# Attention loop of a hybrid trunk step: the order of high and low weight parts, an exponential, and two page gathers

## The chip, the cores and the metric

One Trainium2 chip, 8 cores. Each core runs the same program on its own inputs, with no traffic between cores. The time is device microseconds from start to end of the slowest core, and the figure compared is the median of several runs.

## The reference, cut to what matters

One layer of a decoder trunk on a prompt of 528 positions (16 learned ones ahead) and on 8 single-token samples, each with 4,096 cached positions in pages of 128:

```python
h = x @ w_in                       # q latent, kv latent, rope key, retention q k v gate, two branch gates ga, gb
A = mla(...)                       # low-rank attention, causal; for samples over 32 cached pages as well
B = retention(...)                 # decayed recurrence, group norm, swish gate from rg
m = sigmoid(ga) * (A @ w_attn_out) + sigmoid(gb) * (B @ w_ret_out)
x = LN1(alpha * x + m @ w_o)
x = LN2(alpha * x + conv_ffn(x))   # 22 tiles of 128 hidden columns
```

It returns both outputs, the latent and rope rows, the retention states and the convolution states.

## The kernel before, in words

**Tiling.** Each core owns 64 prompt positions (with two ahead of them, for the convolution) and one sample: 67 columns. It recomputes keys and values of all 530 positions itself. Weights come from HBM in slabs of 128 x 2048 float32 (1 MB). SP issues all slab loads in one order (`SLABS`), each when the slab before it in the same place of SBUF has been used (`slab_load`, L551). So the time of an issue follows TensorE.

**High and low parts.** Many products are made of float32r parts. ScalarE copies a value with rounding (the high part), VectorE subtracts it from the value (the low part), and TensorE adds three products. For the mixer's weights this goes by half slabs, "mix parts" of 128 x 1024: `mix_high(i)` (L801, ScalarE, to one of four buffers, `WHI`), `mix_lower(i)` (L1155, VectorE, over the slab itself) and `mix_part(i)` (L1697, L1698 with the high part, L1701 with the low part, TensorE). Parts 0 to 3 are those of the slabs `ga00` and `ga01` of the first gate.

**Order of the work.** Every engine's program is written out by hand; engines wait for each other's named steps (`wait`, `after`). Ahead of the attention loop TensorE makes the retention gate's projection (`rg`, L1520), spreads the rope parts of the queries (L1594, L1597), and turns the rope pages (L1648). ScalarE makes the tanh of `rg` (L783, with a table load ahead of it), copies the high rope parts of the queries (L786) and keeps the rope pages (L790). VectorE makes the swish from the tanh (L1141), then the low rope parts (L1144). L1597 writes the bank that the swish reads; the first scores wait for L1144.

**The attention loop** has 8 passes (`for h in range(HEADS)`). In passes 0 to 4 a unit of 128 rows (16 in the first) of prompt scores is made (`scores`, L1659), VectorE adds the mask (L1166) and takes the maximum (L1169), ScalarE makes the exponential (L857), VectorE the reciprocal (L1175) and the probabilities (L1177); TensorE turns the probabilities one pass later (L1605). In each pass TensorE also turns two tiles of cached pages (L1613) through one PSUM bank: ScalarE copies the first out (`pages_kept`, L836), VectorE the second (L1189), and the next turn waits for the copy. Every second pass the pages are scored (L1625) and summed (L1638, L1642). Between them stands one mix part.

**Page gathers.** POOL issues the gather of the rope pages (L621) and four gathers of 8 page tiles each (L629, 1 MB each, indirect). Gathers 0 and 1 go out at once; gather 2 waits until the slab `uq`, lent a place in the pages' buffer, has been used, gather 3 the same for `rg0` (`LENT`). Pages of gather 2 are first turned in pass 4, those of gather 3 in pass 6.

The lines on VectorE's side of the loop:

```python
for h in range(HEADS):
    if h < UNITS:
        scores(h)
        probs(h)
    mix_lower(h + 1)
    j = 2 * h + 1
    dve.wait_ge(pe_done, after(pe_done, f"pages turned {j}"))
```

Of the kernel before, what the change touches and what calls it, by code (L numbers as in the profile page):

```python
# [25 lines left out]
ACT = mybir.ActivationFunctionType  # L26
# [6 lines left out]
P = 128  # L33
# [16 lines left out]
UNITS = PAIRS + 1  # L50
# [134 lines left out]
class Steps:  # L185
# [16 lines left out]
    def after(self, sem, name):  # L202

        if self.known is None:
            return 1
        engine, n = self.known[name]
        assert engine == sem.name, (name, engine)
        return n


def build(nc, io, known):
# [4 lines left out]
    with ctx:  # L216
# [86 lines left out]
        SG, GT = put([P, RH, NO]), put([P, RH, NO])  # L303
# [171 lines left out]
        def bank4(b, n=4, w=NO, stride=None):  # L475

            stride = stride or (NW if w == NO else w)
            return PS[:, b, 0:n * stride].rearrange("p (a c) -> p a c", a=n)[:, :, 0:w]
# [128 lines left out]
        @block.gpsimd  # L607
        def _(pool):
            latent_rows = io["cache_c"].rearrange("n (q r) c -> (n q) (r c)", q=16)
            rope_rows = io["cache_r"].rearrange("n (q r) c -> (n q) (r c)", q=4)  # L610

            pool.wait_ge(pe_done, after(pe_done, f"x turned {NT - 1}"))
            nc.gpsimd.memset(LASTQ[:], 0.0).then_inc(pool_done, at(pool_done, "quarters cleared"))
            pool.wait_ge(pe_done, after(pe_done, "used k1"))
            for tail in (QNW[:, 3 * NO:], QNOW[:, 4 * NO:], RQW[:, RH * NO:], OLATW[:, 2 * HEADS * NO:],
                         CTX[:, :, CA:].bitcast(F32), CTL[:, :, CA:].bitcast(F32)):
                nc.gpsimd.memset(tail, 0.0)
            nc.gpsimd.memset(QS[:], 0.0).then_inc(pool_done, at(pool_done, "surplus columns"))

            pool.wait_ge(dve_done, after(dve_done, "page rows"))  # L620
            nc.gpsimd.indirect_dma_start(  # L621
                out=PGR[:].rearrange("p r c -> p (r c)"), out_offset=None, in_=rope_rows,
                in_offset=bass.IndirectOffsetOnAxis(ap=IDX[:, 5:6], axis=0)).then_inc(s_rpage, 16)
            for j in range(4):
                for name in LENT:

                    if LENT[name] == j:
                        pool.wait_ge(pe_done, after(pe_done, f"used {name}"))
                nc.gpsimd.indirect_dma_start(  # L629
                    out=PGC[:, 8 * j:8 * j + 8, :].rearrange("p r c -> p (r c)"), out_offset=None, in_=latent_rows,  # L630
                    in_offset=bass.IndirectOffsetOnAxis(ap=IDX[:, 1 + j:2 + j], axis=0)).then_inc(s_page[j], 16)

        @block.scalar
        def _(act):
# [144 lines left out]
            for dst, src in absorbed_parts(QH):  # L779
                i = A.activation(dst, src, ACT.Copy)  # L780
            i.then_inc(act_done, at(act_done, "q absorbed high"))
            act.wait_ge(pe_done, after(pe_done, "rg"))
            A.activation(GT[:], bank4(5), ACT.Tanh, scale=0.5).then_inc(act_done, at(act_done, "rg tanh"))  # L783
            act.wait_ge(pe_done, after(pe_done, "q rope by head"))
            for dst, src in rope_parts(slice(0, P)):
                i = A.activation(dst, src, ACT.Copy)  # L786
            i.then_inc(act_done, at(act_done, "q rope high"))

            act.wait_ge(pe_done, after(pe_done, "rope pages turned"))
            A.activation(RPT[:].rearrange("p a c -> p (a c)").rearrange("p (b c) -> p b c", b=2), PS[:, 2:4, :], ACT.Copy  # L790
                         ).then_inc(act_done, at(act_done, "rope pages by feature"))

            def mix_high(i):

                name = MIX_SLABS[i // 2]
                landed(act, name)
                if i >= 4:
                    act.wait_ge(pe_done, after(pe_done, f"mix part {i - 4}"))
                elif i == 0:
                    act.wait_ge(pe_done, after(pe_done, "used rq1"))  # L800
                A.activation(WHI[i % 4][:], slab(name)[:, SLAB // 2 * (i % 2):SLAB // 2 * (i % 2 + 1)], ACT.Copy  # L801
                             ).then_inc(act_done, at(act_done, f"mix high {i}"))

            def gate(name):

# [33 lines left out]
            def page_scores_kept(g):  # L839
# [1 line left out]
                if g >= 2:  # L841
                    act.wait_ge(pe_done, after(pe_done, f"pages summed {g - 2}"))
                A.activation(SCT[:, g % 2, :], bank(7, 2 * P, 2 * P), ACT.Copy).then_inc(act_done, at(act_done, f"page scores kept {g}"))

            for i in range(2):
                mix_high(i)

            for h in range(HEADS):
                if h and h % 2 == 0:
# [105 lines left out]
        def _(dve):  # L955
# [224 lines left out]
            for h in range(HEADS):  # L1180
                if h < UNITS:
                    scores(h)
                    probs(h)
                mix_lower(h + 1)
                j = 2 * h + 1
                dve.wait_ge(pe_done, after(pe_done, f"pages turned {j}"))
                if j >= 4:
                    dve.wait_ge(pe_done, after(pe_done, f"pages scored {j // 4 - 1}"))
                V.tensor_copy(CPT[:, j % 4, :, :].rearrange("p a c -> p (a c)"), bank(6, 512)).then_inc(*step(f"pages by feature {j}"))  # L1189
# [843 lines left out]
```

## Time and profile before

| | us |
|---|---|
| median of 3 runs | 363.42 (362.74 to 363.79) |
| the profiled execution | 363.4 |
| its span on core 1, the slowest | 361.6 |
| the other cores' spans | 357.3 to 361.0 |
| TensorE busy on core 1 | 329.9 (91%) |
| VectorE, ScalarE busy | 201.7, 141.3 |

The span runs from the first to the last instruction of a core; the profiled execution's own time holds 1.8 us more. All times of views are from the span's start of the core named. Page and views are of core 1 unless another core is named. A row of the timeline tells start, duration, engine, line, operation, destination<-sources and shape, and in brackets how long the engine stood idle before and what ended it. The views are read in this order: the page's chain, the cores, the chain in order of time, the timeline of the engines that wait for each other, the DMA queues, and windows with the granted clock.

### The profile page before, as it was taken

Reading aid. Unit: us, or ns where it says so; the run is one execution under the profiler, and the core shown is the slowest. Engines: PE = TensorE matmul, PEld = TensorE weight load, DVE = VectorE, ACT = ScalarE, POOL = GpSimd, SP = SyncE. Lnnn points to the kernel's source line nnn. Section 1 sums busy time; section 2 is a strip of 40 time slices with the busy share of each in tenths; the row PEclk is TensorE's granted clock in tenths of the full one; section 3 lists DMA queues with packets and bytes.
Section 4 is the critical chain, followed back from the end, with each engine's and each line's share of the span. In section 5 each row is a group of like instructions: output and inputs, shape, how many; then the busy total and the mean of one; then the engine's idle time right before and its main releaser. Section 6 shows DMA issues by size and latency. Waiting matters only on the chain.

```text
span 361.6 us, 5863 instructions; the slowest of 8 cores (357.3 to 361.6 us)
## 1 busy us (share of the span) xinstructions
PE 329.9 (91%) x2354; PEld 274.8 (76%) x2354; DVE 201.7 (56%) x432; ACT 141.3 (39%) x269; POOL 6.7 (2%) x17
## 2 busy tenths in 40 slices
PE   0698999999999889889999989959999999999992
PEld 0597886899999668657668556549998888998881
DVE  1899652654333577633860378854545455555455
ACT  1664365333024655643262436434123322323321
POOL 0000000001201000000000000000000000000000
PEclk9999999999999999999998999978999999999999
DMA  7999300530999741232664079999999999995001
GB/s 200 317 246 345 118 3 13 221 116 2 278 319 340 289 132 41 112 130 101 204 241 166 2 242 299 348 302 351 338 338 346 338 346 337 334 347 226 0 2 35
DMA packets 12232, 76.51 MB, mean 212 GB/s; under 512 B 1794, under 2 KB 2434, under 8 KB 3629
## 3 DMA queue, kind: packets, MB, share of 16 engines
q1 hardware_dynamic: 11191, 71.08, 58.3%
q0 software_dynamic: 720, 4.72, 4.1%
q10 hardware_dynamic: 294, 0.33, 0.4%
q8 instruction: 19, 0.31, 0.3%
q14 instruction: 8, 0.07, 0.1%
HBM read 75.34 MB, written 0.79 MB: 211 GB/s over the span
## 4 chain that ended last, share of the span: by engine, by line
PE 76%; DVE 12%; DMA 6%; ACT 2%; issue 2%; DVEq 0%; ACTq 0%
PE PS L1890 23%; PE PS L1432 13%; PE PS L1901 8%; DMA sb<-w_all 4%; PE PS L1520 4%; PE PS L1697 4%; PE PS L1701 4%; PE PS L1698 3%; PE PS L1672 3%; DMA sb<-x_rows 2%; PE PS L1613 2%; PE PS L1779 2%; PE PS L1724 1%; PE PS L1625 1%; DVE sb L1189 1%
## 5 line engine op out<-in xcount | busy, mean ns | idle before, releaser
L1890 PEld LDWEIGHTS PS<-sb,sb 128*128 128x128 f32 x704 | 84.5, 197 | 4.0 <-ACT sb L926 1.4
L1890 PE MATMUL PS<-sb,sb 128*128 128x112 f32 x704 | 84.5, 280 | 1.3 <-DVE sb L1316 1.3
L1432 PE MATMUL PS<-sb,sb 128*128 128x266 f32 (+3 forms) x312 | 48.5, 314 | 1.1 <-DVE sb L1011 1.1
L1432 PEld LDWEIGHTS PS<-sb,sb 128*128 128x128 f32 x312 | 43.8, 189 | 5.5 <-issue 2.5
L1346 DVE TENSOR_TENSOR sb<-sb,sb 128x1024 fp32r<-128x1024 f32 x22 | 27.0, 1225 | 27.7 <-ACT sb L934 27.7
L1155 DVE TENSOR_TENSOR sb<-sb,sb 128x1024 fp32r<-128x1024 f32 x32 | 38.3, 1218 | 3.8 <-ACT sb L801 3.6
L801 ACT ACTIVATE sb<-sb 128x1024 fp32r<-128x1024 f32 x32 | 32.9, 1053 | 8.2 <-PE PS L1701 4.0
L1901 PE MATMUL PS<-sb,sb 128*67 128x512 f32 x132 | 35.1, 404 | 0.0
L934 ACT ACTIVATE sb<-sb 128x1024 fp32r<-128x1024 f32 x22 | 23.2, 1057 | 25.2 <-PE PS L1901 25.2
L1697 PE MATMUL PS<-sb,sb 128*67 128x512 f32 x64 | 26.3, 411 | 1.3 <-DVE sb L1250 1.3
L1520 PE MATMUL PS<-sb,sb 128*128 128x112 f32 x224 | 25.8, 275 | 0.0
L1520 PEld LDWEIGHTS PS<-sb,sb 128*128 128x128 f32 x224 | 25.3, 192 | 0.1
L944 ACT ACTIVATE sb<-PS 128x67 f32<-128x67 f32 x22 | 5.0, 228 | 52.1 <-PE PS L1890 52.1
L1698 PE MATMUL PS<-sb,sb 128*67 128x512 f32 x64 | 25.1, 392 | 0.0
L1901 PEld LDWEIGHTS PS<-sb,sb 128*67 128x67 f32 x132 | 17.3, 138 | 8.6
L1701 PE MATMUL PS<-sb,sb 128*67 128x512 f32 x64 | 20.0, 394 | 0.0
L1324 DVE TENSOR_SCALAR sb<-sb,sb 128x67 f32<-128x67 f32 x22 | 7.0, 317 | 21.2 <-ACT sb L944 21.2
L1400 PE MATMUL PS<-sb,sb 128*128 128x128 f32 (+1 forms) x40 | 6.6, 321 | 11.2 <-DVE sb L978 11.2
L1448 PE MATMUL PS<-sb,sb 128*128 128x288 f32 (+1 forms) x72 | 15.1, 376 | 1.5 <-ACT sb L668 1.1
L1448 PEld LDWEIGHTS PS<-sb,sb 128*128 128x128 f32 x72 | 13.0, 227 | 3.4 <-ACT sb L668 1.5
L740 ACT ACTIVATE sb<-PS 64x2 f32<-64x2 f32 (+2 forms) x18 | 7.0, 386 | 20.7 <-PE PS L1432 17.3
L1400 PEld LDWEIGHTS PS<-sb,sb 128*128 128x128 f32 (+1 forms) x40 | 5.6, 172 | 11.7 <-issue 10.5
(236 smaller groups left out, 404.1 us busy)
## 6 DMA issues: line engine op xcount, KB each, us to landing
sb<-w_all SPq DMA_DIRECT2D x50, 1024.0 KB, 17.3
sb<-w_own SPq DMA_DIRECT2D x10, 1024.0 KB, 16.4
sb<-x_rows SPq DMA_DIRECT2D x4, 512.0 KB, 10.4
sb<-consts SPq DMA_DIRECT2D x1, 1959.0 KB, 29.7
sb<-w_c SPq DMA_DIRECT2D x1, 1152.0 KB, 11.5
sb<-w_ukv SPq DMA_DIRECT2D x1, 1024.0 KB, 31.2
sb<-state SPq DMA_DIRECT2D x1, 256.0 KB, 5.7
state_s_out<-sb SPq DMA_DIRECT2D x1, 256.0 KB, 5.6
```

Of the source, the lines that this page charges most:

```text
L801: A.activation(WHI[i % 4][:], slab(name)[:, SLAB // 2 * (i % 2):SLAB // 2 * (i % 2 + 1)], ACT.Copy).then_inc(act_done, at(act_done, f"mix ...
L934: A.activation(WOH[:, f % 3, :], out_rows(f), ACT.Copy).then_inc(act_done, at(act_done, f"out high {f}"))
L1155: V.tensor_tensor(mix_low[name][:, part], slab(name)[:, part], WHI[i % 4][:].bitcast(F32), ALU.subtract).then_inc(*step(f"mix low {i}"))
L1346: V.tensor_tensor(WOL[:, f % 3, :], out_rows(f), WOH[:, f % 3, :].bitcast(F32), ALU.subtract).then_inc(*step(f"out low {f}"))
L1432: i = T.matmul(out, x, w, start=k == 0 and n == 0, stop=k == KT - 1 and n == 2)
L1448: i = T.matmul(out, (XH, XL)[xp][:, k, tcols(t)], w_parts(k)[wp], start=n == 0 and k == 0, stop=n == 2 and k == KT - 1)
L1520: i = T.matmul(bank(b, NW, NW * m), w(k), cols, start=k == 0, stop=k == nk - 1)
L1697: T.matmul(out, xs[0][:, k0 + kk, :], high[:, 512 * kk:512 * kk + 512], start=first and kk == 0, stop=False, skip_group_check=summed)
L1698: T.matmul(out, xs[1][:, k0 + kk, :], high[:, 512 * kk:512 * kk + 512], start=False, stop=False, skip_group_check=summed)
L1701: m = T.matmul(out, xs[0][:, k0 + kk, :], low[:, 512 * kk:512 * kk + 512], start=False, stop=last and kk == 1, skip_group_check=summed)
L1890: i = T.matmul(bank(b, n, NW * m), block_of(f, 8 * m + k), X2W[:, NO * k:NO * k + n], start=k == 0, stop=k == KT - 1)
L1901: i = T.matmul(bank(4 + j, D // 2, 0, NO), h[:, f % 4, :], w, start=f == 0 and n == 0, stop=f == FT - 1 and n == 2)
```

## The change

Four places, in three engines' programs:

- POOL: gather 2 waits, besides, until the slab `ga00` has landed, and gather 3 until `ga01` has.
- ScalarE: `mix_high(0)` and `mix_high(1)` move from just ahead of the loop to just behind the high parts of the absorbed queries, ahead of the tanh, the high rope parts and the rope pages.
- VectorE: in passes 0 to 4 `mix_lower(h + 1)` moves between `scores` and `probs`. The page copy stays last in the pass.

```diff
--- before.py
+++ after.py
@@ -626,6 +626,8 @@
 
                     if LENT[name] == j:
                         pool.wait_ge(pe_done, after(pe_done, f"used {name}"))
+                if j >= 2:
+                    landed(pool, f"ga0{j - 2}")
                 nc.gpsimd.indirect_dma_start(
                     out=PGC[:, 8 * j:8 * j + 8, :].rearrange("p r c -> p (r c)"), out_offset=None, in_=latent_rows,
                     in_offset=bass.IndirectOffsetOnAxis(ap=IDX[:, 1 + j:2 + j], axis=0)).then_inc(s_page[j], 16)
@@ -779,16 +781,6 @@
             for dst, src in absorbed_parts(QH):
                 i = A.activation(dst, src, ACT.Copy)
             i.then_inc(act_done, at(act_done, "q absorbed high"))
-            act.wait_ge(pe_done, after(pe_done, "rg"))
-            A.activation(GT[:], bank4(5), ACT.Tanh, scale=0.5).then_inc(act_done, at(act_done, "rg tanh"))
-            act.wait_ge(pe_done, after(pe_done, "q rope by head"))
-            for dst, src in rope_parts(slice(0, P)):
-                i = A.activation(dst, src, ACT.Copy)
-            i.then_inc(act_done, at(act_done, "q rope high"))
-
-            act.wait_ge(pe_done, after(pe_done, "rope pages turned"))
-            A.activation(RPT[:].rearrange("p a c -> p (a c)").rearrange("p (b c) -> p b c", b=2), PS[:, 2:4, :], ACT.Copy
-                         ).then_inc(act_done, at(act_done, "rope pages by feature"))
 
             def mix_high(i):
 
@@ -800,6 +792,19 @@
                     act.wait_ge(pe_done, after(pe_done, "used rq1"))
                 A.activation(WHI[i % 4][:], slab(name)[:, SLAB // 2 * (i % 2):SLAB // 2 * (i % 2 + 1)], ACT.Copy
                              ).then_inc(act_done, at(act_done, f"mix high {i}"))
+
+            for i in range(2):
+                mix_high(i)
+            act.wait_ge(pe_done, after(pe_done, "rg"))
+            A.activation(GT[:], bank4(5), ACT.Tanh, scale=0.5).then_inc(act_done, at(act_done, "rg tanh"))
+            act.wait_ge(pe_done, after(pe_done, "q rope by head"))
+            for dst, src in rope_parts(slice(0, P)):
+                i = A.activation(dst, src, ACT.Copy)
+            i.then_inc(act_done, at(act_done, "q rope high"))
+
+            act.wait_ge(pe_done, after(pe_done, "rope pages turned"))
+            A.activation(RPT[:].rearrange("p a c -> p (a c)").rearrange("p (b c) -> p b c", b=2), PS[:, 2:4, :], ACT.Copy
+                         ).then_inc(act_done, at(act_done, "rope pages by feature"))
 
             def gate(name):
 
@@ -841,9 +846,6 @@
                 if g >= 2:
                     act.wait_ge(pe_done, after(pe_done, f"pages summed {g - 2}"))
                 A.activation(SCT[:, g % 2, :], bank(7, 2 * P, 2 * P), ACT.Copy).then_inc(act_done, at(act_done, f"page scores kept {g}"))
-
-            for i in range(2):
-                mix_high(i)
 
             for h in range(HEADS):
                 if h and h % 2 == 0:
@@ -1180,8 +1182,9 @@
             for h in range(HEADS):
                 if h < UNITS:
                     scores(h)
+                mix_lower(h + 1)
+                if h < UNITS:
                     probs(h)
-                mix_lower(h + 1)
                 j = 2 * h + 1
                 dve.wait_ge(pe_done, after(pe_done, f"pages turned {j}"))
                 if j >= 4:
```

ScalarE's order ahead of the loop, first before, then in the change. `sb_153` is the slab `ga00`, `sb_107` and `sb_108` the first two high buffers, `sb_88` the tanh of the gate, `sb_73` the rope parts of the queries, `sb_114` the rope pages, `sb_126` pages by feature:

```order
L780 ACTIVATE sb_76<-sb_95 128x512
L783 ACT_TABLE_LOAD
L783 ACTIVATE sb_88<-PS 128x268
L786 ACTIVATE sb_73<-PS 128x2x4
L786 ACTIVATE sb_73<-PS 128x2x128
L786 ACTIVATE sb_73<-PS 128x2x4
L786 ACTIVATE sb_73<-PS 128x2x128
L790 ACTIVATE sb_114<-PS 128x1024
L801 ACTIVATE sb_107<-sb_153 128x1024
L801 ACTIVATE sb_108<-sb_153 128x1024
L836 ACTIVATE sb_126<-PS 128x512
```

```order
L782 ACTIVATE sb_76<-sb_95 128x512
L793 ACTIVATE sb_107<-sb_153 128x1024
L793 ACTIVATE sb_108<-sb_153 128x1024
L799 ACT_TABLE_LOAD
L799 ACTIVATE sb_88<-PS 128x268
L802 ACTIVATE sb_73<-PS 128x2x4
L802 ACTIVATE sb_73<-PS 128x2x128
L802 ACTIVATE sb_73<-PS 128x2x4
L802 ACTIVATE sb_73<-PS 128x2x128
L806 ACTIVATE sb_114<-PS 128x1024
L841 ACTIVATE sb_126<-PS 128x512
```

The two high parts moved up by seven instructions, and the table load now stands behind them, just ahead of the tanh.

VectorE's order in pass 1 (rows of mask, maximum, reciprocal, probabilities, low part, page copy), first before, then in the change. `sb_112` is the scores' buffer, `sb_169` a low part:

```order
L1166 TENSOR_TENSOR sb_112<-PS,sb_50 128x532
L1169 TENSOR_REDUCE sb_58<-sb_112 128x1
L1175 RECIPROCAL sb_58<-sb_58 128x1
L1177 TENSOR_SCALAR sb_112<-sb_112,sb_58 128x532
L1155 TENSOR_TENSOR sb_169<-sb_152,sb_109 128x1024
L1189 COPY sb_126<-PS 128x512
```

```order
L1168 TENSOR_TENSOR sb_112<-PS,sb_50 128x532
L1171 TENSOR_REDUCE sb_58<-sb_112 128x1
L1157 TENSOR_TENSOR sb_169<-sb_152,sb_109 128x1024
L1177 RECIPROCAL sb_58<-sb_58 128x1
L1179 TENSOR_SCALAR sb_112<-sb_112,sb_58 128x532
L1192 COPY sb_126<-PS 128x512
```

The low part now stands ahead of the reciprocal, which waits for the exponential; the copy is last in both.

## Rows read from the trace of the kernel before

**Rows 1.** The page, part 4: the chain that ended last, by engine

```profile
PE 76%; DVE 12%; DMA 6%; ACT 2%; issue 2%; DVEq 0%; ACTq 0%
```

**Rows 2.** Cores: span, mean granted TensorE clock

```profile
core 1: 361.6 us, clock 0.983
```

**Rows 3.** Chain in order of time, core 1: start us, us, what

```profile
105.32 15.46 DMA sb<-w_all
...
126.09 1.13 DVE sb L1155
```

**Rows 4.** Timeline, TensorE, core 1: start us, us, instruction, [idle before <-releaser]

```profile
120.64 1.88 PE L1659 MATMUL PS<-sb,sb 128*16 128x266 f32 x14 [1.02 <-DVE sb L1147]
...
124.53 1.97 PE L1659 MATMUL PS<-sb,sb 128*128 128x266 f32 x14
127.88 0.66 PE L1613 MATMUL PS<-sb,sb 128*128 128x128 f32 x4 [1.39 <-DVE sb L1189]
...
144.47 1.07 PE L1625 MATMUL PS<-sb,sb 128*32 128x256 f32 x16 [0.45 <-DVE sb L1189]
...
150.00 0.66 PE L1613 MATMUL PS<-sb,sb 128*128 128x128 f32 x4 [0.66 <-DVE sb L1189]
```

**Rows 5.** Timeline, ScalarE and VectorE, core 1, then the tanh of core 0

```profile
112.55 1.28 ACT L783 ACT_TABLE_LOAD   x1
...
117.39 0.39 ACT L783 ACTIVATE sb<-PS 128x268 f32<-128x268 f32 x1 [3.56 <-PE PS L1520]
...
118.31 0.80 ACT L786 ACTIVATE sb<-PS 128x8 fp32r<-128x8 f32 x4 [0.53 <-PE PS L1594]
...
119.14 0.93 DVE L1144 TENSOR_TENSOR sb<-PS,sb 64x8 fp32r<-64x8 f32 x4 [0.89 <-ACT sb L786]
...
120.80 2.01 ACT L801 ACTIVATE sb<-sb 128x1024 fp32r<-128x1024 f32 x2
...
123.04 0.69 DVE L1166 TENSOR_TENSOR sb<-PS,sb 16x532 f32<-16x532 f32 x1
...
125.42 0.15 DVE L1175 RECIPROCAL sb<-sb 16x1 f32<-16x1 f32 x1 [0.96 <-ACT sb L857]
...
116.01 0.39 ACT L783 ACTIVATE sb<-PS 128x268 f32<-128x268 f32 x1 [3.56 <-PE PS L1520]
```

**Rows 6.** DMA queues: core 1 86:105.32, 105.32:113.32; core 0 86:103.94; gathers, whole span

```profile
q1 hardware_dynamic: 408, 3.06, 49.4%
q0 software_dynamic: 229, 1.22, 23.2%
...
q0 software_dynamic: 198, 1.43, 52.8%
q1 hardware_dynamic: 202, 1.24, 46.6%
...
sb<-w_all SPq DMA_DIRECT2D x1, 1024.0 KB, 15.5
...
q1 hardware_dynamic: 486, 3.59, 59.1%
q0 software_dynamic: 275, 1.56, 29.1%
...
sb<-cache_c,sb POOLq DMA_INDIRECT x4, 15.4
```

**Rows 7.** Windows (last three columns: PEclk, DMA share, GB/s); then timeline, TensorE

```profile
196.00:199.00 3.00, 3.00 (x8) 2.02 (x6) 0.00 (x0) 0.29 (x1) 0.00 (x0) 0.50 0.00 0
...
240.50:247.00 6.50, 5.86 (x27) 5.89 (x28) 1.86 (x5) 1.42 (x3) 0.00 (x0) 0.50 1.00 263
...
195.72 4.31 PE L1672 MATMUL PS<-sb,sb 128*128 128x264 f32 x10
...
200.51 2.58 PE L1672 MATMUL PS<-sb,sb 128*128 128x264 f32 x10
...
239.17 0.71 PE L1860 MATMUL PS<-sb,sb 67*128 67x67 f32 x8 [2.46 <-DVE sb L1310]
```

More of the change, by code:

```diff
@@ L781, in _, with mix_high @@
             i.then_inc(act_done, at(act_done, "q absorbed high"))
+            def mix_high(i):
+                name = MIX_SLABS[i // 2]
+                landed(act, name)
+                if i >= 4:
+                    act.wait_ge(pe_done, after(pe_done, f"mix part {i - 4}"))
+                elif i == 0:
+                    act.wait_ge(pe_done, after(pe_done, "used rq1"))
+                A.activation(WHI[i % 4][:], slab(name)[:, SLAB // 2 * (i % 2):SLAB // 2 * (i % 2 + 1)], ACT.Copy
+                             ).then_inc(act_done, at(act_done, f"mix high {i}"))
+            for i in range(2):
+                mix_high(i)
             act.wait_ge(pe_done, after(pe_done, "rg"))
@@ L791, in _ @@
                          ).then_inc(act_done, at(act_done, "rope pages by feature"))
[L793 to L802, printed above, removed]
             def gate(name):
```

## The prediction

> **What bounds the kernel now.** I read the page first. The chain that ended last is three quarters TensorE, with a DMA part of 6% [rows 1], so a gain must come from a place where TensorE stands still or from that DMA. The list of cores comes next: the profiled core, core 1, is the slowest, with 361.6 us and a mean clock of 0.983 [rows 2]. The run around it took 363.4 us, so 1.8 us lie around the span, and the median of the three runs shown is 363.42: sums are made against 363.4. About 0.3%, 1.1 us, is what a measurement of this kernel can tell from no change.
>
> The chain in order of time then shows the two things that the change touches [rows 3]: 15.46 us in which the slab `ga00` is on its way, and, on VectorE, a low part (1.13 us) just ahead of the page copy that TensorE waits for. The timeline of TensorE gives the size of the waits at the attention loop [rows 4]: 1.02 us ahead of the first scores, 1.39 us in pass 0, 0.45 us ahead of the page scores of pass 4 (they wait for the copy of pass 3) and 0.66 us in pass 4. Passes 5 to 7 have waits of the same kind, which the change leaves alone. For the rest of the loop TensorE works and sets the pace, so these waits are all that can be won there. The timeline of ScalarE and VectorE says how the waits come about [rows 5], the DMA queues when `ga00` can land [rows 6], and the windows with the granted clock what a pause of TensorE can cost afterwards [rows 7].
>
> **The low part while the exponential runs.** In pass 0 the mask starts at 123.04 and TensorE resumes at 127.88, 4.84 us later; 0.96 us of that VectorE idles for the exponential [rows 4, 5]. Now the low part fills this hole, so the path is 4.84 - 0.96 = 3.88 us. With the mask right behind the scores (120.64 + 1.88 = 122.52), the copy would free TensorE at 126.4, and TensorE itself is ready at 124.53 + 1.97 = 126.50. The wait of 1.39 us goes whole. In pass 3 the wait of 0.45 us shrinks by the part that isn't the start of that operation itself, which I take as 0.24 us: 0.2 won. In pass 4 the exponential itself comes late, and its end still leads to the copy, but 1.2 us of low part no longer lie between; the copy then waits for TensorE's own transposes, and I take 0.45 of the 0.66 us. Passes 5 to 7 have no exponential and keep their order. Passes 1 and 2 have no wait to lose. Sum: 1.39 + 0.2 + 0.45, rounded to 2.05 us, with 1.4 (pass 0 alone) and 2.5 us (all three waits whole) as ends.
>
> **The first two high parts ahead of the tanh.** ScalarE works in order. Behind the two high parts (2.01 us together) now stand the table load (1.28 us) and the tanh of the retention gate [rows 5]; behind the tanh stand the rope parts of the queries, the swish on VectorE, the spread of the queries on TensorE (it takes the bank that the swish reads), the rope pages and the first scores. The tanh ran at 117.39. It keeps that time only if `ga00` has landed 3.3 us earlier, by 114.1.
>
> When does it land? Four slabs (4.19 MB), the mask and the rope gather with two page gathers (2.62 MB) were issued ahead. On core 1 the slab queue had moved 3.06 MB and the gather queue 1.22 MB when `ga00` was issued at 105.32 [rows 6]. So 1.17 and 1.40 MB were left ahead of it or beside it, and with its own 1.05 MB that makes 3.62 MB; the queues moved 2.67 MB in the next 8 us, 0.334 MB per us. Without the third gather the slab is there after 10.8 us, at 116.2, instead of 120.8. That is 2.1 us too late for the tanh. ScalarE gives back up to 0.53 us, since the rope parts had waited that long for TensorE behind the tanh [rows 5]. So the first scores come 1.6 to 2.1 us late; I take 1.9. On core 0 it is otherwise: 0.63 and 1.06 MB were left at 103.94, 2.74 MB with the slab, 8.2 us, so it lands at 112.2, and its tanh (116.01) is not touched. Core 0 is one of the cores that lead, though, and the run ends with the last. Ends of this term: 0 (core 0's case everywhere) and 2.6 us (the slab lands 0.5 us later and nothing is given back).
>
> **The held gathers.** POOL has nothing behind them. Gather 2 now starts at 116.2 instead of 108.24, gather 3 when `ga01` lands, which itself comes sooner than now. A gather takes 15.4 us to land in the middle [rows 6], so even at that both are in before 140. Pages of gather 2 are first turned in pass 4, after 144 [rows 4]. SP waits for neither of them. Price 0; if that cover were gone, pass 4 would wait for the gather. `gb00` is issued when mix part 1 is done, as before. The second slab landed late only for ScalarE's third high part, which ran behind the exponential anyway: 0.
>
> **What a pause does to the clock.** TensorE's pause ahead of the first scores grows from 1.02 us to nearly 3 us, and the pause is now in two parts: some 2 us ahead of the spread of the queries, then eight transposes, then again nearly 1 us. One place of this kernel looks like that: ahead of the layer norm's transposes TensorE idles 2.46 us, then turns for 0.71 us and idles again, and behind it the granted clock is 0.50 for at least 6.5 us [rows 7], the lower level, 1.2 GHz. Ten matmuls that take 2.58 us at a clock of 1.00 took 4.31 us at 0.50, in a shorter such stretch at 196 us [rows 7]: 1.7 us lost. Today the clock stays at 1.00 through the first scores. With the longer pause I expect it to drop there once. The loss depends on how much of the stretch falls on work and how much on the rest of the pause: from 0 to 1.7 us for a short stretch, and 3.3 us (half of 6.5) for a long one. I take 0.9, half of the short one, as some of it must lie over the pause.
>
> The Trainium skill (TensorE: Matmul & The Clock Gate, Part 1: The HAM clock gate) says of this gate that "the default state is throttled, and activity releases the throttle", which speaks against any change that lets TensorE idle longer. By this rule the sum holds the 0.9 us; by the rows around the first scores as they are today, it wouldn't.
>
> **Sum.** 1.9 (late scores) - 2.05 (waits of the loop) + 0.9 (clock) = +0.75 us: 363.4 + 0.8 = 364.2 us. That is +0.2%, a time that a measurement can hardly tell from no change. Behind the loop TensorE sets the pace to the end, so what is lost or won at 163 us is lost or won at the end.
>
> **Rivals.**
> - *The clock holds.* Late scores and shorter waits, no drop: 363.4 - 0.15 = 363.3 us. For it: today a pause of 1.02 us with the same transposes passes without a drop, and the pause of 1.39 us a few us later disappears. Against it: the layer norm's pause.
> - *The slab is in time on all cores.* Then the whole 2.05 us are won and the clock has no reason to drop: 361.3 us. For it: core 0, where the sum above has room to spare. Against it: 3.62 MB ahead on core 1 at 0.334 MB per us; it would have to land 2.1 us before that. It decides at a landing of 114.1 on the cores that end last.
> - *Slower: the clock stays down as long as at the layer norm.* A place, the first scores; a price, 3.3 us in place of 0.9: 363.4 - 0.15 + 3.3 = 366.5 us. It decides when the first half-speed stretch is itself broken by the second part of the pause, so that full speed comes back only after another. Against it: behind the pause there is dense work, and the stretch at 196 us was short.
> - *The hold does nothing for the slab.* If `ga00` still lands at 120.8, the tanh comes 6.7 us late, 6.4 with what ScalarE gives back: 363.4 + 6.4 - 2.05 + 0.9 = 368.7 us. Against it: from 113.3 to 120.8 the slab's queue shared the engines with the gathers, and nothing else was there to share with.
>
> The Trainium skill (DMA: Bandwidth & Descriptors, Queues, rings and completion order) has each DMA engine take turns between the queues that hold work. By that rule the last rival is out, and a rule that served one queue first would give its 368.7 us.
>
> **How the numbers follow.** The forecast has a chance of 0.48, with a range of its own from 363.3 to 365.3; the clock holds 0.22; in time everywhere 0.17; long drop 0.10; no help from the hold 0.03. Faster by over 0.3% means under 362.3: the third case and 0.05 of the lower tails, 0.22. Slower means over 364.5: the last two and four tenths of the forecast, 0.13 + 0.19 = 0.32. The rest, 0.46, is within 0.3%. The range 361.5 to 366.0 leaves out half of the case in time everywhere, and most of the two slower ones, under 0.2 together.
>
> **What would show it.** On core 1: `ga00` landing near 116.2; the high parts (L793) right behind, the table load, the tanh (L799) near 119.5; the first scores near 122.5 with an idle time ahead of them and ahead of the spread of the queries; the granted clock at 0.50 in a stretch that begins between 120 and 124; the wait of the page transposes in pass 0 gone; a reciprocal (L1177) that no longer waits for the exponential; core 0 gaining 1.5 us or more. The prediction is wrong if the tanh on the last cores keeps its distance to the end of the gate's matmuls, if the clock stays at 1.00 there, or if the waits in passes 0, 3 and 4 stay.

## The result and the profile after

The changed kernel takes 364.64 us (median of 19 runs), the kernel before 363.46 us in 20 runs beside them. The ratio is 1.0034, with a 95% interval of 1.0021 to 1.0046: slower by 0.34%, 1.2 us. Executions over 1.5% longer than the fastest of their kernel, with a lower granted clock on some cores, are left out of every median and ratio (one of the changed kernel, at 398.0 us). The forecast was 364.2, +0.75 us. The time lies inside the range, and the three effects that it was added up from are all there. But two of them, the late scores and the loop, came out larger than forecast, and the third did so on two cores. That the total is near is in part luck, since the two errors have opposite signs.

The page's chain by engine, now of core 2:

```profile
PE 83%; DVE 9%; DMA 5%; ACT 1%; issue 1%; DVEq 0%; ACTq 0%
```

Against [rows 1] VectorE has lost 3 points and the DMA one: in the loop's first passes the low part is off the chain, the slab is not. The cores of this execution (365.6 us):

```profile
core 0: 362.1 us, clock 0.978
core 1: 357.2 us, clock 0.988
core 2: 363.8 us, clock 0.979
core 3: 359.0 us, clock 0.983
core 4: 359.2 us, clock 0.983
core 5: 362.4 us, clock 0.978
core 6: 363.5 us, clock 0.979
core 7: 358.4 us, clock 0.983
```

Four cores end at 362.1 to 363.8 with a clock of 0.978 or 0.979, four at 357.2 to 359.2. Before, all eight lay within 4.3 us; now it is 6.6. The change helped one half and hurt the other, and the slowest core is the time.

ScalarE, then TensorE, on core 2, one of the slow half:

```profile
118.47 2.00 ACT L793 ACTIVATE sb<-sb 128x1024 fp32r<-128x1024 f32 x2 [5.58 <-DMA sb<-w_all]
120.49 1.28 ACT L799 ACT_TABLE_LOAD   x1
121.79 0.39 ACT L799 ACTIVATE sb<-PS 128x268 f32<-128x268 f32 x1
...
117.76 1.08 PE L1597 MATMUL PS<-sb,sb 128*128 128x268 f32 x4
122.70 0.39 PE L1600 MATMUL PS<-sb,sb 128*128 128x8 f32 x2 [3.86 <-DVE sb L1143]
122.95 1.92 PE L1651 MATMUL PS<-sb,sb 128*128 128x128 f32 x8
124.52 2.82 PE L1662 MATMUL PS<-sb,sb 128*16 128x266 f32 x14
```

The slab, the two high parts, the table load and the tanh are now one chain. The gate's matmuls are done at 117.93, the tanh comes at 121.79, 3.86 us later, and TensorE waits 3.86 us for the swish (L1143). Then eight transposes take 1.92 us, where they take 1.07 at full clock, and the first scores 2.82, where they took 1.88 [rows 4]. The same on core 1, one of the fast half:

```profile
114.47 2.00 ACT L793 ACTIVATE sb<-sb 128x1024 fp32r<-128x1024 f32 x2 [2.68 <-DMA sb<-w_all]
...
117.79 0.39 ACT L799 ACTIVATE sb<-PS 128x268 f32<-128x268 f32 x1
...
118.70 0.39 PE L1600 MATMUL PS<-sb,sb 128*128 128x8 f32 x2 [1.17 <-DVE sb L1143]
118.95 1.07 PE L1651 MATMUL PS<-sb,sb 128*128 128x128 f32 x8
120.41 1.88 PE L1662 MATMUL PS<-sb,sb 128*16 128x266 f32 x14 [0.40 <-DVE sb L1149]
```

Its slab is there 4 us sooner, its tanh 1.2 us late (the gate's matmuls end at 116.62), and the clock full. Windows of core 2 show the drop (last three columns: PEclk, DMA share, GB/s), then the whole stretch on core 0 and on core 1:

```profile
120.00:124.00 4.00, 1.30 (x7) 1.30 (x8) 1.50 (x7) 2.84 (x7) 0.16 (x1) 0.87 0.90 326
124.00:127.00 3.00, 3.00 (x18) 2.22 (x17) 1.20 (x2) 1.02 (x1) 1.08 (x1) 0.60 0.67 273
...
110.00:135.00 25.00, 21.45 (x145) 18.43 (x145) 11.42 (x26) 12.53 (x25) 1.88 (x2) 0.86 0.60 211
...
110.00:135.00 25.00, 23.44 (x188) 19.76 (x187) 15.10 (x31) 13.93 (x31) 2.37 (x2) 1.00 0.62 216
```

A mean of 0.86 over 25 us is (1 - 0.86) x 25 x 2 = 7 us at the lower level, 1.2 GHz. Cores 0 and 5 have this long drop; cores 2 and 6 have 0.93, 3.5 us. Before the change the same stretch was at 1.00 on all eight cores.

TensorE's waits on core 2, in the loop:

```profile
152.04 0.66 PE L1616 MATMUL PS<-sb,sb 128*128 128x128 f32 x4 [0.24 <-DVE sb L1192]
...
155.39 1.07 PE L1628 MATMUL PS<-sb,sb 128*32 128x256 f32 x16 [0.33 <-DVE sb L1192]
...
160.51 0.66 PE L1616 MATMUL PS<-sb,sb 128*128 128x128 f32 x4 [0.78 <-DVE sb L1192]
...
163.86 1.07 PE L1628 MATMUL PS<-sb,sb 128*32 128x256 f32 x16 [0.88 <-DVE sb L1192]
```

These four are all that is left. The waits of passes 0 and 3 [rows 4] are gone, that of pass 4 fell from 0.66 to 0.24, and passes 5 to 7 are as before. A wait in pass 1 is gone too; it stood on core 1 before the change:

```profile
132.88 1.07 PE L1625 MATMUL PS<-sb,sb 128*32 128x256 f32 x16 [0.24 <-issue]
```

### The profile page after: what moved, and what is told of

The parts are those of the page before. It is cut to its first block, busy times and chain, and to the rows that moved or that the text cites. A ratio compares the mean times of both kernels' runs of the same rounds, so it can differ in the third digit from the quotient of the medians.

```text
span 363.8 us, 5865 instructions; the slowest of 8 cores (357.2 to 363.8 us)
## 1 busy us (share of the span) xinstructions
PE 332.4 (91%) x2354; PEld 277.1 (76%) x2354; DVE 201.6 (55%) x432; ACT 141.1 (39%) x269; POOL 6.7 (2%) x17
## 4 chain that ended last, share of the span: by engine, by line
PE 83%; DVE 9%; DMA 5%; ACT 1%; issue 1%; DVEq 0%; ACTq 0%
PE PS L1893 22%; PE PS L1435 13%; PE PS L1904 8%; PE PS L1523 4%; PE PS L1700 4%; PE PS L1704 4%; PE PS L1701 4%; DMA sb<-w_all 4%; PE PS L1675 3%; PE PS L1662 3%; PE PS L1616 2%; PE PS L1451 2%; DMA sb<-x_rows 2%; PE PS L1782 2%; PE PS L1727 1%; PE PS L1403 1%
## 5 line engine op out<-in xcount | busy, mean ns | idle before, releaser
L946 ACT ACTIVATE sb<-PS 128x67 f32<-128x67 f32 x22 | 5.0, 228 | 52.1 <-PE PS L1893 52.1
L1451 PE MATMUL PS<-sb,sb 128*128 128x288 f32 (+1 forms) x72 | 16.1, 394 | 1.5 <-ACT sb L670 1.0
```

The costliest lines, as they stand in the source:

```text
L1451: i = T.matmul(out, (XH, XL)[xp][:, k, tcols(t)], w_parts(k)[wp], start=n == 0 and k == 0, stop=n == 2 and k == KT - 1)
```

## The experiments

Ten kernels were run, each in 5 rounds beside the kernel before. For all of them the trace gives one figure per core: the time from the end of the gate's matmuls (the last row of `rg`) to the first weighing (L1672 before, L1675 after). It leaves out what the change doesn't touch. From there to the end TensorE sets the pace, but that takes 195.8 to 199.2 us by core, with the clock (see the last section), so the totals follow the figure only roughly. "Trailing" is, in each pair of cores 2k and 2k+1, the one that reaches the end of the gate's matmuls later. The kernel before had medians of 363.59 us beside e1, e2, e3 and e5, 363.33 beside e6 to e9, and 364.11 beside e4 and e10, so kernels are best compared by their ratios.

| kernel | ratio to before (95%) | us | leading cores | trailing cores |
|---|---|---|---|---|
| before | | 363.46 | 45.2 | 45.2 to 45.7 |
| changed | 1.0034 (1.0021, 1.0046) | 364.64 | 42.9 to 43.4 | 46.5 to 47.5 |
| e1 low parts' move alone | 0.9945 (0.9926, 0.9965) | 361.23 | 42.9 | 42.9 to 43.3 |
| e2 high parts' move alone | 1.0167 (1.0141, 1.0194) | 369.15 | 47.8 to 50.1 | 52.1 to 53.4 |
| e3 hold alone | 0.9997 (0.9978, 1.0017) | 363.09 | 45.2 to 45.4 | 45.2 to 45.4 |
| e5 changed, low parts as before | 1.0083 (1.0055, 1.0112) | 365.93 | 45.0 to 45.8 | 48.4 to 49.9 |
| e6 high parts behind the rope parts | 0.9936 (0.9912, 0.9960) | 361.05 | 42.7 | 42.7 |
| e7 filled pause | 0.9991 (0.9971, 1.0010) | 363.03 | 44.1 | 44.9 to 45.6 |
| e8 gather 1 held too | 0.9971 (0.9948, 0.9994) | 362.20 | 42.7 to 42.8 | 43.4 to 44.5 |
| e9 table load first | 0.9991 (0.9969, 1.0012) | 363.27 | 42.7 | 43.4 to 45.8 |
| e4 low parts and hold | 0.9930 (0.9903, 0.9957) | 361.32 | 42.9 | 42.9 |
| e10 e6 without the hold | 0.9922 (0.9894, 0.9950) | 361.54 | 42.7 to 42.8 | 42.8 to 43.5 |

### The parts alone

**Low parts' move.**

```diff
                     scores(h)
+                mix_lower(h + 1)
+                if h < UNITS:
                     probs(h)
-                mix_lower(h + 1)
```

> The kernel before with one part of the change: in passes 0 to 4 the low part of the weights stands between the maximum and the reciprocal. Theory (the late slab and the clock cost more than the whole change won; the waits of the loop alone are worth something): in pass 0 the low part fills 0.96 us of VectorE's wait for the exponential, in passes 3 and 4 the waits of 0.45 and 0.66 us shrink by 0.2 and 0.45, the first scores keep their time and the clock its 1.00: 1.4 to 1.6 us less than before, a ratio of 0.996. Rival (the waits in the loop only move on to the next wait, so that nothing is left at the end of the loop): a ratio of 1.000.

By the ratio it gained 2.0 us, more than the 1.4 to 1.6 expected, and the rival is out. VectorE's pass 0 on its core 1:

```profile
122.59 1.23 DVE L1155 TENSOR_TENSOR sb<-sb,sb 128x1024 fp32r<-128x1024 f32 x1 [1.36 <-ACT sb L801]
123.73 0.69 DVE L1166 TENSOR_TENSOR sb<-PS,sb 16x532 f32<-16x532 f32 x1
...
125.08 1.20 DVE L1155 TENSOR_TENSOR sb<-sb,sb 128x1024 fp32r<-128x1024 f32 x1
126.21 0.14 DVE L1175 RECIPROCAL sb<-sb 16x1 f32<-16x1 f32 x1
...
126.81 0.67 DVE L1190 COPY sb<-PS 128x512 f32<-128x512 f32 x1
```

The reciprocal follows without an idle time. The first low part, still behind the late high part, holds the mask back by some 0.2 us only, and TensorE has no wait in pass 0. (On two trailing cores, 5 and 7, the slab came late for the high parts, and waits of 0.30 and 0.49 us stayed in pass 0.) So the high parts needed no move at all for this gain.

**High parts' move alone, hold alone.** The diffs are ScalarE's and POOL's hunks of the change.

> The kernel before with ScalarE's part alone: the first two high parts ahead of the gate's tanh, the gathers not held, the low parts where they were. Theory (the tanh comes when the slab ga00 has landed, plus 3.3 us): the slab lands near 120.8 as before the change, the tanh 6 to 7 us late, the clock drops once near the first scores, about 1 us of the loop's waits is gone since ScalarE is free for the first exponential: 5 to 7 us more than before, a ratio of 1.014 to 1.019. Rival (the hold of the gathers does nothing for the slab, which comes at 118 because of its own queue): the same as the whole change without the low parts' move, 1.5 to 3 us more than before.

> The kernel before with POOL's part alone: gather 2 waits for ga00 and gather 3 for ga01. Theory (nothing waits for the gathers, and before the change nobody on the path waited for ga00): ga00 lands at 114 to 118.5, the high parts follow right behind the rope pages as before, ratio 0.999 to 1.001. Rival (the held gathers collide with later slabs, which then come late for a wait that TensorE sees, or gather 2 is late for pass 4): 0.5 us or more above before, with an idle time of TensorE ahead of a page turn in pass 4 or later.

Both came out by the theory: 5.6 to 6.1 us more, by medians and by ratio, and no change that can be told. ScalarE on core 2 of the high parts' move alone:

```profile
121.13 2.00 ACT L791 ACTIVATE sb<-sb 128x1024 fp32r<-128x1024 f32 x2 [8.43 <-DMA sb<-w_all]
...
124.44 0.39 ACT L797 ACTIVATE sb<-PS 128x268 f32<-128x268 f32 x1
```

On the trailing cores the slab lets ScalarE go on at 120.4 to 121.3; with the hold it was 117.7 to 118.5. The hold is worth about 3 us to the slab, and the kernel needs that only because the tanh stands behind it.

**Low parts' move undone.**

```diff
                 if h < UNITS:
                     scores(h)
-                mix_lower(h + 1)
-                if h < UNITS:
                     probs(h)
+                mix_lower(h + 1)
```

> The changed kernel with VectorE's part undone: high parts ahead of the tanh and gathers held, the low parts behind the probabilities. It shows what the low parts' move is worth when the high parts are early. Theory (in the change some 2 us of the loop's waits are gone, and part of that comes from ScalarE's move, since the first exponential no longer stands behind two high parts): the wait of pass 0 comes back in part, with those of passes 3 and 4: 0.8 to 1.6 us above the changed kernel, 366 us, ratio to before 1.006 to 1.008. Rival (the whole gain of the loop is the low parts' move): 2 us or more above the changed kernel, ratio 1.009 or more. Second rival (the waits vanished only because the first scores are late, so that VectorE has caught up): nothing above the changed kernel, ratio 1.003.

It took 1.3 us more than the changed kernel by the medians and 1.8 by the ratios. The theory had 0.8 to 1.6 and the first rival 2 or more, so the time does not decide between them. The trace does: from the tanh to the weighing, at full clock, it is 44.3 to 44.5 us on the leading cores against 42.0, 2.3 to 2.5 us. That is what the low parts' move gained alone, too (45.2 to 42.9). On the trailing cores, compared at drops of the same length, it is 2.1 to 2.3 us. The total shows less, since no core of this execution met the later drop of the clock that the last section describes, and five of the changed kernel did. So the first rival is the one that holds, core by core: the loop's gain is the low parts' move, with the high parts early or late, and ScalarE's move adds 0.2 (42.9 to 42.7). The second rival (the waits vanished only because of the late scores) is out.

### The late slab

**Gather 1 held too.**

```diff
-                if j >= 2:
-                    landed(pool, f"ga0{j - 2}")
+                if j >= 1:
+                    landed(pool, f"ga0{max(j - 2, 0)}")
```

> The changed kernel with gather 1 held as well until ga00 has landed: 1 MB less on its way beside the slab on every core. Theory (what lies ahead of the slab and beside it sets its landing): 1 MB at some 0.33 MB per us is up to 3 us, ga00 lands at 115 to 116 on the trailing cores, the tanh comes 0.5 to 1.5 us late instead of 3.2 to 3.9, the clock stays at 1.00 or drops shortly; 2.5 to 4 us less than the changed kernel, a ratio to before of 0.993 to 0.997. Rival (the slab's own queue is what is slow, and the gather takes nothing from it): ga00 lands at 117.5 to 118.5 as before, ratio 1.003. Second rival (gather 1 now comes too late for the page turns of pass 2): the slab is early, but TensorE waits ahead of a page turn near 132 us.

It took 2.3 us less than the changed kernel, a little short of the expected 2.5 to 4. ScalarE on its trailing core 3, ahead of the loop and in pass 1, and TensorE's row behind it:

```profile
114.41 2.00 ACT L793 ACTIVATE sb<-sb 128x1024 fp32r<-128x1024 f32 x2 [1.61 <-DMA sb<-w_all]
...
117.72 0.40 ACT L799 ACTIVATE sb<-PS 128x268 f32<-128x268 f32 x1
...
128.67 1.06 ACT L793 ACTIVATE sb<-sb 128x1024 fp32r<-128x1024 f32 x1 [3.50 <-DMA sb<-w_all]
...
130.27 0.66 PE L1616 MATMUL PS<-sb,sb 128*128 128x128 f32 x4 [1.59 <-ACT sb L841]
```

The high parts start at 114.1 to 114.6 on the trailing cores, 3.7 us sooner in the mean for 1 MB less beside the slab, the tanh is in time to 0.5 us, and the clock stays at 1.00 from 110 to 135 on all cores. This is the forecast's own condition (a landing by about 114.1) made true. But gathers 1 and 2 now go out together when `ga00` has landed, beside `ga01`; ScalarE stands idle for it 3.50 us, and through ScalarE's order the page copy and TensorE wait 1.59 us. The stall moved one slab on; neither rival had named that.

**Table load first.**

```diff
+            A.activation(SM[:, 64:65], early("ln_eps"), ACT.Tanh)
             for i in range(2):
                 mix_high(i)
```

> The changed kernel with one tanh of a single column ahead of the first high parts, so that ScalarE loads its table (1.28 us) while it waits for the slab. Theory (slab, two high parts, table load and tanh are one chain on the last cores): the tanh and the first scores come 1.28 us sooner on all trailing cores, and the pause of TensorE shrinks to 2 to 2.6 us, so that the clock drops for a shorter time or not at all: 1.2 to 2.2 us less than the changed kernel, a ratio to before of 0.997 to 1.000. Rival (the chain is bound elsewhere, as by the matmuls of the rope parts): 1.003 as the changed kernel.

It took 1.4 us less than the changed kernel, within the 1.2 to 2.2 expected. On its core 2 the load ran at 112.16, the high parts at 117.54, and the tanh right behind them:

```profile
112.16 1.28 ACT L796 ACT_TABLE_LOAD   x1
...
117.54 2.00 ACT L793 ACTIVATE sb<-sb 128x1024 fp32r<-128x1024 f32 x2 [3.88 <-DMA sb<-w_all]
119.44 0.37 ACT L800 ACTIVATE sb<-PS 128x268 f32<-128x268 f32 x1
```

The page *ScalarE: Activation LUTs* of the Trainium skill (What ACT_TABLE_LOAD costs) puts a load at about 1.28 us, and this case's rows show the same. It adds a drain of about 1.38 us for a switch of sets; here the rows on both sides of the load follow within 0.02 us (in the changed kernel high parts to 120.47, load from 120.49 to 121.77, tanh at 121.79). Moved work had carried the load into the chain; it is no line of the diff, and only the order of instructions shows it.

The clock still fell on three of the four trailing cores, for a mean of 0.93 from 110 to 135. TensorE's pauses there were 1.98, 2.43 and 2.52 us. Behind the 1.39 us of the fourth it stayed at 1.00.

### The clock

**Filled pause.**

```diff
+            wait("a:q absorbed kept")
+            wait("a:q absorbed high")
+            for _ in range(24):
+                T.matmul(bank(0, CHALF, 0, 16), QH[:, 0, 0:16], CTX[:, 0, 0:CHALF], start=True, stop=True)
             take((5,), "d:q rope blocks")
```

> The changed kernel with 24 more matmuls (the shape of the first scores, 0.134 us each, 3.2 us together) in the pause of TensorE ahead of the spread of the queries; their result is overwritten. Theory (on the cores that end last the pause brings the clock down for 3.4 or 6.8 us and costs 0.95 or 1.75 us): there the filler lies in the pause of 3.2 to 3.9 us, the first scores start at the same distance from the gate's matmuls, take 1.88 us again and the loop 39.4 us instead of 40.3 or 41.1: 1 to 1.5 us less than the changed kernel, a ratio to before of 0.999 to 1.001. On the cores that lead the pause was 1.2 us, they become 2 us later and still end ahead of the others. Rival (the late scores alone make the loss, the clock costs nothing at the end): 1.003, as the changed kernel.

It took 1.6 us less than the changed kernel, with 3.27 us of useless work more. TensorE on its trailing core 1:

```profile
118.85 3.27 PE L1602 MATMUL PS<-sb,sb 128*16 128x266 f32 x24
122.24 0.39 PE L1604 MATMUL PS<-sb,sb 128*128 128x8 f32 x2
122.48 1.07 PE L1655 MATMUL PS<-sb,sb 128*128 128x128 f32 x8
123.94 1.88 PE L1666 MATMUL PS<-sb,sb 128*16 128x266 f32 x14 [0.39 <-DVE sb L1149]
```

Transposes and scores are back to 1.07 and 1.88 us. The tanh is nearly as late as in the changed kernel (2.9 to 3.5 us behind the gate's matmuls), so the time from the tanh to the weighing tells the clock's part alone:

| from tanh to weighing, us | |
|---|---|
| changed, leading cores (clock 1.00) | 42.01 to 42.03 |
| filled pause, trailing cores (clock 1.00) | 42.02 to 42.04 |
| changed, cores 2 and 6 (short drop) | 43.07, 43.09 |
| changed, cores 0 and 5 (long drop) | 44.10, 44.14 |

The short drop costs 1.05 us, the long one 2.1. The rival that only the lateness costs is out.

### Versions without the loss

**High parts behind the rope parts.** ScalarE's order is tanh, rope parts, two high parts, rope pages, with the hold and the low parts' move.

```diff
-            for i in range(2):
-                mix_high(i)
             act.wait_ge(pe_done, after(pe_done, "rg"))
...
             i.then_inc(act_done, at(act_done, "q rope high"))
+            for i in range(2):
+                mix_high(i)
```

> The changed kernel, but the first two high parts stand behind the high rope parts of the queries and ahead of the copy of the rope pages, so that neither the tanh nor the rope parts wait for the slab. Theory (only the tanh behind the slab cost time): tanh and first scores keep their time as in the kernel before, the clock stays at 1.00 there, the loop takes 39.4 us from the first scores to the weighing; total as with the low parts' move alone or up to 0.5 us less, a ratio to before of 0.993 to 0.995. Rival (the rope pages, now behind the slab, hold TensorE, since the page sums need them): 1 us or more above the low parts' move alone, with an idle time ahead of the page sums or the first scores.

**Low parts and hold**, with ScalarE as before the change, and **the first of these without the hold**, which takes POOL's two lines out again:

```diff
-                if j >= 2:
-                    landed(pool, f"ga0{j - 2}")
```

> The kernel before with the low parts' move and the held gathers, ScalarE as before. From the first scores to the weighing the low parts' move alone took 39.5 to 39.8 us on most cores and 39.8 to 40.0 on two that end late, where ga00 came just too late for the high parts and TensorE waited 0.30 and 0.49 us in pass 0. Theory (the hold only helps where the slab is late): these two small waits go, every core takes 39.5 to 39.6 us, total as with the low parts' move alone or 0.2 us less, a ratio to before of 0.993 to 0.996. Rival (the held gathers cost something that the unchanged loop had hidden): waits ahead of page turns in passes 4 or 6, ratio 0.997 or more.

> Low parts' move, the first two high parts behind the high rope parts of the queries and ahead of the copy of the rope pages, and the gathers not held. Theory (the hold brings the slab to 118, without it the trailing cores have it near 120.5 to 121): on trailing cores the high parts start at 120.5 to 121.5 instead of 119.0 to 119.8, as late as behind the rope pages, and the low part of pass 0 comes up to 1.5 us later; the first scores keep their time, the loop takes 39.4 us on leading cores and 39.5 to 40.3 on trailing ones: 0 to 0.8 us above the same kernel with the hold, ratio 0.994 to 0.996. Rival (the hold is worth nothing once the tanh does not stand behind the slab): 39.4 us on all cores, ratio 0.9936 as with the hold.

All three beat the kernel before by 0.6 to 0.8% and the changed one by about 1%. Their intervals overlap with each other and with the low parts' move alone, so the times don't rank them. The trace does, by tenths: 42.7 us on every core with the high parts behind the rope parts and the hold, 42.9 on every core with the low parts and the hold, and without the hold trailing cores that reach 43.3 (low parts alone) and 43.5. One row of the last of the three, ScalarE on core 2, says why:

```profile
120.65 2.01 ACT L791 ACTIVATE sb<-sb 128x1024 fp32r<-128x1024 f32 x2 [2.04 <-DMA sb<-w_all]
```

Without the hold the slab is again what ScalarE waits for, here to 120.65, and small waits of 0.20 to 0.25 us come back in pass 0. By this stretch of the trace the hold is worth up to 0.8 us on a trailing core, so the rival that it is worth nothing there is out; the totals do not show it, as the ratio without the hold is no higher. The simplest version is the low parts' move alone: it has nearly the whole gain.

## Why the prediction was right, and where it missed

**The sum.** Forecast: +1.9 (late scores) - 2.05 (loop) + 0.9 (clock) = +0.75. Core 1 before against core 2 after, both the slowest: the weighing moved from 162.81 to 164.86, by +2.05. Of this, 0.58 lies ahead of the change (the gate's matmuls end at 117.35 and 117.93, two cores' own places). The scores stand 6.59 us behind them instead of 3.29: +3.30. The loop at full clock takes 39.40 instead of 42.17: -2.77. The clock adds 40.34 - 39.40 = +0.94. In sum 2.05. The median moved by 1.2 only: this execution is 1.0 above its kernel's median, and the 0.58 may be part of that.

**Landing of the slab: the step that failed.** The forecast was 3.62 MB at a constant 0.334 MB per us, 10.8 us. From the slab's issue at 105.69 on core 2 that leads to 116.5, and the high parts started at 118.47. Packets of core 2 in 105.69:116.54, then in 116.54:118.45, then one queue's in 115.20:116.30:

```profile
DMA packets 542, 3.59 MB, mean 331 GB/s; under 512 B 93, under 2 KB 93, under 8 KB 109
...
DMA packets 4, 0.02 MB, mean 13 GB/s; under 512 B 1, under 2 KB 1, under 8 KB 1
...
q8 instruction: 1, 0.02, 6.0%
```

So the amount and the mean rate were right: 3.59 MB had been moved by 116.54. From 114.0 on the slab's queue was alone, and it still moved 0.90 MB in the last 2.85 us of this. What the forecast took for the landing was the time when nearly all bytes are there. Four packets came behind it, three of 8 KB one after another and a last one of 4 bytes at 118.00, and ScalarE started 0.47 us after that. Together this is the missing 2 us. On the other three trailing cores the high parts started at 117.66 to 118.09, and the last packet came 0.5 to 1.0 us behind the one before it of its kind.

The trace has 16 packets of 4 bytes at the slab's end, as many as there are DMA engines. Fifteen came between 115.34 and 116.53 and the last at 118.00, so it looks as if one share of 16 was late. A 16 KB packet of the queue `instruction` held one engine for 1.06 us, to 116.28, and at 116.26 a packet of the slab starts that takes 0.82 us; the late ones follow it one by one. That the instruction packet held this share back fits, but is not shown: the views do not tell which engine a packet went through.

**Tanh and scores.** From the landing on, the chain was right: high parts, table load, tanh. TensorE's pause lay in one piece of 3.17 to 3.86 us ahead of the spread of the queries, though, and not in two parts. The tanh came 3.2 to 3.9 us late instead of 2.1, and ScalarE gave back 0.3 to 0.6, near the 0.53 taken. So the term was +2.8 to +3.3 instead of +1.9, above its upper end of 2.6.

**Loop.** The wait of pass 0 went whole, as forecast, and pass 4 gave 0.42 for 0.45. Pass 3 gave its whole 0.45 instead of 0.2, and pass 1 gave 0.24, where I had said that it had no wait to lose: the kernel before shows one at 132.88. That makes 2.50, the forecast's upper end; from the first scores to the weighing the loop at full clock takes 2.4 to 3.0 us less than it did, by core. The low parts' move alone, with 2.3 us, shows that nearly all of it is that move's. The forecast's reason for pass 0, that the mask must stand right behind the scores, was not needed.

**Clock.** The drop came where the pause ahead of the first scores led to expect it, and the forecast of 0.9 holds for cores 2 and 6 (1.05). Cores 0 and 5 had the long drop of the third rival, at 2.1 us instead of its 3.3; they were not the last, for a reason given in the last section. By the rule of the Trainium skill quoted there (TensorE: Matmul & The Clock Gate, Part 1: The HAM clock gate) idling costs the clock; the filled pause agrees.

**Cores.** It was said that core 0 would have its slab in time (112.2) and gain 1.5 us, and that the run ends with the last. In this execution core 0 trails and core 1 leads; the leading cores had the slab at 114.1 to 114.9 and gained 1.8 to 2.3 us of the table's figure. Which core of a pair leads changes from run to run, so a forecast goes by leading and trailing, not by number.

**Held gathers, and what became late next.** Price 0 was right (e3). "The second slab landed late only for ScalarE's third high part: 0" held in the changed kernel and fell in e8, where that landing became TensorE's wait.

**The other rivals.** In time on all cores: the mechanism is real, e8 made its condition true and e4 and e6 avoided the condition, and they come to 362.2, 361.3 and 361.1 us, where 361.3 had been worked out. The hold that does nothing: out, since the slab comes about 3 us sooner by it; the changed kernel without it and with the low parts' move was not run, so its 368.7 us stay worked out. (With the 0.53 us that ScalarE gives back, the 6.7 us would be 6.2 and not 6.4, so 368.5.)

## What to carry to other kernels

Ahead of a move of work on an in-order engine, write down what it will wait for on the core that is last, and what stands behind it there, a table load included. A gain that fills an idle time with work already at hand (the low part under the exponential) needs no transfer to be early; take such a part alone first. And the time when the bytes of a transfer have been moved is not yet the time when its reader starts: here the last packets and the start behind them took up to 2 us more, on the one path that had nothing to spare.

## What the runs showed of the hardware

**One core of each pair gets its first bytes later.** In each of the twelve profiled executions the four cores that were first at the end of the gate's matmuls were one of each pair 2k and 2k+1; their partners came 0.2 to 2.5 us later. In the changed kernel SP issued the first load of the stretch at 88.88 on core 2 and at 88.02 on its partner core 3. The busy share of the DMA engines in 40 slices of 90:95 and what was moved, core 2 and then core 3:

```profile
DMA  0000000000096988969999699991998993919978
DMA packets 163, 1.21 MB, mean 242 GB/s; under 512 B 15, under 2 KB 15, under 8 KB 15
...
DMA  9969949699694947949499697979769949977999
DMA packets 287, 2.03 MB, mean 406 GB/s; under 512 B 16, under 2 KB 16, under 8 KB 63
```

Core 2 moved nothing until 91.4, 2.5 us behind the issue; on core 3 the first packet came 0.9 us behind it, at 89.0. So 1.4 of the 5 us are a late start; in the rest core 2 moved 336 GB/s, 45% of what the two moved together per us. The page *HBM Reference* of the Trainium skill (Specifications (TRN2)) has each core of a pair get about half when both stream. The next windows of these cores agree with it: 272 and 297 GB/s in 95:100, 305 and 303 in 100:105. But each core's times count from its own start, so the two windows need not be the same moment. In all twelve executions the wait from this issue to the first packet was 0.9 to 1.0 us on the leading cores and 1.6 to 2.6 on the trailing ones; why was not tried. In the changed kernel a lead of 1.1 to 1.3 us at the gate stood beside one of 3.2 to 3.9 us at the high parts, which started at 114.1 to 114.9 on the leading cores and at 117.7 to 118.5 on the trailing ones.

**A second place where the clock falls.** Behind eight matmuls of one column (L1786) the granted clock falls on some cores for 3.4 us, and ten matmuls take 4.31 instead of 2.66 us [rows 7]. In the changed kernel it did so on core 2 (first row) and not on core 0:

```profile
197.80 4.31 PE L1675 MATMUL PS<-sb,sb 128*128 128x264 f32 x10
...
197.99 2.66 PE L1675 MATMUL PS<-sb,sb 128*128 128x264 f32 x10
```

Five of eight cores had it after (2, 3, 4, 6, 7), one before (core 1, the slowest), five in e1 and none in e4 and e6. It is why cores 2 and 6 ended at 363.8 and 363.5 and cores 0 and 5, which had lost 1 us more at the first scores, at 362.1 and 362.4: from the weighing to the end it was 198.9 and 199.0 us on the former and 197.0 and 196.9 on the latter. It adds 1.65 us to these ten matmuls, so part of the difference between kernels with equal work ahead of it is this. Whether the one-column matmuls bring it, and what selects the cores, was not tried.
